# One native 128-column product on constant tables ahead of each turn of two TensorE loops

**Profile.** How to read it: one execution, slowest core, us unless ns; L and a number is a source line. 1 busy time by engine, 2 the same in 40 slices (tenths; PEclk the granted TensorE clock), 3 DMA queues, 4 the chain that set the end, 5 groups by cost and what they waited for, 6 DMA issues and landing times.

```text
span 1158.5 us, 18518 instructions
## 1 busy us (share of the span) xinstructions
PE 1131.1 (98%) x7359; PEld 1011.1 (87%) x7359; DVE 778.3 (67%) x1061; ACT 507.2 (44%) x647; POOL 109.4 (9%) x172
## 2 busy tenths in 40 slices
PE   6999999999999999999999999999999999999997
PEld 5789999998889997877887888878999999988887
DVE  4789888867887656567763456855868888863322
ACT  6445544454212465555464321234445545442322
POOL 2000000002221032120210024300000000000000
PEclk9899999999999999999999999999999999999999
DMA  9424333337886222121312457642223333332211
GB/s 351 160 83 135 109 109 107 99 108 246 282 284 217 73 74 73 40 73 42 105 37 74 163 174 245 192 145 73 74 73 109 109 109 109 109 123 85 93 64 73
DMA packets 115799, 144.83 MB, mean 125 GB/s; under 512 B 4420, under 2 KB 103136, under 8 KB 115744
## 3 DMA queue, kind: packets, MB, share of 16 engines
q1 hardware_dynamic: 106800, 113.32, 30.1%
q0 software_dynamic: 8704, 30.68, 7.7%
q10 hardware_dynamic: 240, 0.08, 0.0%
HBM read 140.65 MB, written 2.10 MB: 123 GB/s over the span
## 4 chain that ended last, share of the span: by engine, by line
PE 86%; DVE 7%; ACT 4%; issue 1%; DMA 1%; SPq 0%; DVEq 0%; ACTq 0%
PE PS L891 29%; PE PS L643 16%; PE PS L645 16%; PE PS L644 16%; PE PS L1066 1%; PE PS L688 1%; PE PS L690 1%; PE PS L689 1%; DVE ACC L1919 1%; DMA ADA<-in_w_ada_dram 1%; DVE ACC_FIRSTa L1930 1%; PE PS L970 1%; ACT WH L1277 1%; PE PS L805 1%; DVE ACC_FIRSTb L1930 1%
## 5 line engine op out<-in xcount | busy, mean ns | idle before, releaser
L1817 DVE TENSOR_TENSOR WL<-RAW,WH 128x2048 fp32r<-128x2048 f32 (+2 forms) x55 | 120.5, 2190 | 137.5 <-ACT WH L1277 137.3
L643 PE MATMUL PS<-HH,WH 128*128 128x512 f32 (+2 forms) x488 | 186.6, 382 | 4.3 <-DVE HL L1845 3.2
L1277 ACT ACTIVATE WH<-RAW 128x2048 fp32r<-128x2048 f32 (+2 forms) x55 | 100.5, 1828 | 189.8 <-PE PS L645 181.1
L645 PE MATMUL PS<-HH,WL 128*128 128x512 f32 (+2 forms) x488 | 178.3, 365 | 0.0
L644 PE MATMUL PS<-HL,WH 128*128 128x512 f32 (+2 forms) x488 | 177.8, 364 | 0.0
L891 PE MATMUL PS<-HH,WH 128*128 128x256 f32 x576 | 160.5, 279 | 0.7 <-DVE WL L2107 0.6
L891 PE MATMUL PS<-HH,WL 128*128 128x256 f32 x576 | 159.9, 278 | 0.0
L891 PE MATMUL PS<-HL,WH 128*128 128x256 f32 x576 | 159.9, 278 | 0.0
L643 PE MATMUL PS<-UH,WH 128*128 128x512 f32 (+1 forms) x416 | 146.7, 353 | 0.0
L645 PE MATMUL PS<-UH,WL 128*128 128x512 f32 (+1 forms) x416 | 146.3, 352 | 0.0
L644 PE MATMUL PS<-UL,WH 128*128 128x512 f32 (+1 forms) x416 | 145.6, 350 | 0.0
(11 more groups left out here) (345 smaller groups left out, 2219.6 us busy)
## 6 DMA issues: line engine op xcount, KB each, us to landing
RAW<-in_ffn_w_in_dram SPq DMA_DIRECT2D x42, 1024.0 KB, 5.1
ADAW<-in_w_ada_dram POOLq DMA_DIRECT2D x56, 512.0 KB, 6.0
RAW<-in_w_in_mix_dram SPq DMA_DIRECT2D x22, 1024.0 KB, 5.2
RAW<-in_ffn_w_down_dram SPq DMA_DIRECT2D x16, 1024.0 KB, 5.1
ADA<-in_w_ada_dram SPq DMA_DIRECT2D x16, 512.0 KB, 10.5
RAW<-in_ffn_w_down_dram SPq DMA_DIRECT2D x7, 768.0 KB, 5.7
RAW<-in_w_out_dram SPq DMA_DIRECT2D x3, 1024.0 KB, 5.8
XST<-in_x_dram SPq DMA_DIRECT2D x4, 512.0 KB, 5.3
```

What stands on the lines that cost most here:

```text
L643: mm(ps, whi, ahi, start=start, stop=False)
L645: return mm(ps, wlo, ahi, start=False, stop=stop)
L1277: A(WH[slot(n)][:, 0:size], RAW[slot(n)][:, 0:size], ACT.Copy).then_inc(unit_hi, 1)
L1817: V.tensor_tensor(WL[s][:, 0:size], RAW[s][:, 0:size], WH[s][:, 0:size].bitcast(F32), ALU.subtract)\
```

**Timings so far.**

- median of 3 runs: 1167.45 us (1165.51 to 1167.72)
- the profiled execution's own time: 1160.54 us
- its span: 1158.5 us
- mean granted clock: 0.995
- PE busy: 1131.1 us (98%)
- VectorE (DVE) busy: 778.3 us (67%)
- ScalarE (ACT) busy: 507.2 us (44%)
- share of L891 in the chain that ended last: 29%

**Reference program.**

```python
def swiglu(h, w_in, w_down):
    gate, up = jnp.split(h @ w_in, 2, axis=-1)
    return (jax.nn.silu(gate) * up) @ w_down

    h = modulate(rms_norm(x, norm_gains[l, 0]), mod[:, 0, 0], mod[:, 0, 1])
    x = x + 0.5 * mod[:, 0, 2][:, None, :] * swiglu(h, ffn1_w_in[l], ffn1_w_down[l])
    ...
    h = modulate(rms_norm(x, norm_gains[l, 2]), mod[:, 2, 0], mod[:, 2, 1])
    x = x + 0.5 * mod[:, 2, 2][:, None, :] * swiglu(h, ffn2_w_in[l], ffn2_w_down[l])
```

**Patch.** At the head of each turn of either loop, behind its two waits, TensorE runs one product of the table ONES (as weights) with the 128 columns of the table IDENT, into columns 0 to 127 of the first bank. Nothing reads that result. 9 turns in each of 2 loops make 18 such products.

```diff
@@ seven_products(which, i, half)
                 else:
                     pe.wait_ge(umul_done, 1 + NP * which + i)
                 pe.wait_ge(op_lo, 3 * u + 2)
+                if half == 0:
+                    mm(PS[:, c11, 0:P], ONES[:, :], IDENT[:, :], start=True, stop=True, skip_group_check=True)
                 product(c11, (one, 0), *b11, True, prod)
                 product(c22_, (one, 2), *t1, True, prod)
                 pe.wait_ge(seed_b, u + 1)
```

**After the run.** Run time stayed within half a per cent, up by 0.28%.

The changed kernel takes 1170.43 us (1168.11 to 1171.29, 13 runs), the kernel before 1166.89 us in the same rounds (1165.51 to 1167.72, 13 runs): ratio 1.0028, 95% interval 1.0021 to 1.0036. That is 3.5 us slower.

What follows compares the result with a forecast made beforehand. TensorE was taken to bound both loops. Up to 13.6 us gained by the quick pace, less 4.5 us for 18 native products, gave 9 us, so 1159 us, range 1156 to 1172.5.

Steps and rivals of the forecast that it cites:

- What bounds the loops: Both loops: TensorE is busy without a gap, the only wait 0.3 us in each, so its time is the kernel's.
- VectorE would keep up at the quick pace: Both loops: VectorE, busy 17.2 of 19.8 us a turn, still keeps up with turns of 19 us.
- Two paces in the profile before, and the usual run slow in both loops: Loop products run steadily at 117.9 or 113.3 ns; the unprofiled median, 1167.45 us, was read as slow in both loops.
- The cost of a native product: Head of each turn: 0.25 us with the break in the stream, 18 x 0.25 = 4.5 us, all on the path.
- that the product brings each turn to the quick pace: Both loops: each turn goes quick behind the product and stays so, up to 13.6 us gained before the product's cost.
- The other side: Both loops: the product leaves or sets the pace slow and its cost stands alone, 1172 us; slower by over 0.2%: 0.36.

**Why the prediction was wrong.**

A turn is one pass of either TensorE loop, 168 products of 256 columns. These are split products, on the fp32r parts; a native one works on plain float32 tiles. The two paces are 113.3 ns (quick) and 117.8 ns (slow) from the start of one product to the next.

**The main cause.** The change made the kernel 3.5 us slower because each of the 18 native products stands in TensorE's gapless stream and costs its own two passes, 0.22 us: 18 x 0.22 = 4.0 us. Each pass is held for the time of its weight load, 0.11 us. In the profile after, a steady turn is 20.01 us where a turn without the product is 19.79 us; with the product issued twice it is 20.24 us. Against a kernel with the product only once ahead of each loop, whose loops take 178.78 us each once that product's 0.22 us is taken off, the loops after take 180.69 us: 2 x 1.91 = 3.8 us more. The measured medians differ by 3.5 us, 1170.43 against 1166.89 us, with 2.5 to 4.2 us as the 95% interval.

**What bounds the loops: right.** The forecast had TensorE bound there without slack, so that whatever a turn takes on it the kernel takes. All that was added to a turn, a product or a wait, lengthened that turn in the profiles. That VectorE would keep up at the quick pace is right for the steady turns too: in the second loop of the profile before they took 19.04 us and waited for nothing.

**Two paces in the profile before, and the usual run slow in both loops: right, as far as the profiles go.** The two paces are there. With one native product ahead of each loop, the profile shows 1379 products in a row at 117.8 ns and no quick stretch in either loop, and that execution took 1167.17 us, which is the usual time of the kernel before. No usual execution of the kernel before itself has a profile; this one stands in for it. Its profiled execution, 1160.54 us, was an unusual one: it had the quick pace in the second loop from the second turn on, 172.67 us in place of 178.8 us. In later rounds four of 40 unprofiled runs of the kernel before were as short, 1158.05 to 1160.58 us. So the 7.5 us between the spans of before and after (1158.5 and 1166.0 us) are not the effect of the change, which the medians give.

**The cost of a native product: the size was nearly right, the reason was missing.** The forecast had 0.25 us each, 4.5 us in all; it is 0.22 us and 4.0 us. It is not set by the columns: with 8 columns the turn stayed at 20.01 us. A split product of 128 columns costs 0.11 us, as much as one of 256. What counts is the weight loads, one for a split product and two for a native one, each about 0.11 us of the stream. In the profile before, native passes of 64 columns on weights of 128 columns start 0.112 us apart, and on weights of 64 columns 0.058 us apart. The Trainium skill, TensorE: Matmul & The Clock Gate, section "Back-to-back issue gap", says that the spacing in a stream of weight loads and matmuls is set by both; this trace agrees, with 0.11 us from load to load under a matmul of 8 columns.

**The step that failed: that the product brings each turn to the quick pace.** This was the likeliest case of the forecast, 13.6 us gained at most and 1159 us in the end, 11 us under the measured time. In the profile after, all 16 turns from the second on run at 117.8 ns behind their native product. Only the first half of each loop's first turn ran at 113.3 ns, and behind other native products at that place it came out either way: with 8 columns one of the two was quick and one slow, with the product twice, or once ahead of the loop, both were slow. So the product does not by itself bring the quick pace. The forecast had inferred it from two places of three where a quick stretch followed native products of an attention head, and had set aside the native sums of 256 columns near 387 and 800 us with the slow pace behind them, products on ONES like the added one. Those were the nearer likeness. An added product may even end the quick pace: with a split product of 128 columns at the place, both loops came quick (113.2 ns) to the second turn and left its head slow. (The head has waits of its own, and in the first loop of the profile before the quick pace once ended at a wait alone, so this is not shown.) None of the 43 runs with a product at the head of every turn, native or split, was shorter than slow turns and an early start of the first loop (about 2 us) explain, while four of 53 of the kernel before were. That hints that added products end or prevent quick stretches, and no more, as such runs are rare.

**A quick first half turn gave little.** Its 83 intervals at the quick pace are worth 83 x 4.5 ns = 0.37 us, but the second half of the turn then waited 0.55 us for VectorE's split, against 0.28 us in the loop that was slow there (the first loop of the kernel with one native product ahead of it). That half began 10.32 us behind the turn's first product after (77.89 to 88.21), and 10.42 us in the slow loop (80.10 to 90.52): 0.10 us gained.

**The other side** was in the forecast, with its cost: the product leaves the pace slow, 1172 us. That is what happened, 1.6 us lower: 0.6 us since the kernel before took 1166.89 us in these rounds and not 1167.45, and 1.0 us since the products cost 3.5 us and not 4.5.

**What stays open** is what sets the pace. In the loops it changed only at a wait in the program, with or without idle time, or at an added product, never elsewhere in the stream. A real stop of TensorE at each turn's head (0.38 us in the first loop, 0.32 us in the second) left all later turns of the profiled execution slow too. But five of that kernel's ten runs were 5 us or more shorter than such turns make, and they have no profiles. No run produced the quick pace at will.

**What to carry to other kernels.**

Where the same instruction shows two paces in one trace, take more than one execution before a change is measured against that trace: the profiled execution here was 6.3 us below the median of 13 others (1166.89 us), more than the effect of the change. A filler product of up to 128 columns in a gapless stream is priced by its weight loads and not by its columns, and a float32 product on plain tiles has two. A correlation of a pace with what ran before it should be weighed first on the places where the stream looks most like the one to be changed.

**What the runs showed of the hardware.**

- A split (fp32r) product of 128 columns takes as long in the stream as one of 256: 0.11 us against 0.118 us. A native one of 8 columns takes as long as one of 128: 0.22 us.
- Native passes of 64 columns start 0.112 us apart on weights of 128 columns and 0.058 us apart on weights of 64 columns. A native pass of 256 columns takes 0.215 us.
- The same product of 256 columns runs steadily either at 117.8 ns or at 113.3 ns, at a granted clock of 1.00 in both. One pace held for 1379 products in a row.
- Waiting for its own last product costs TensorE 0.32 to 0.38 us in the profiled execution of this stream, beyond the pace.
